# Attention steps that alternate between the two heads of a pair, in a one-core encoder layer

### What is the reference?

```python
def forgetting_attention(q, k, v, f_logit, b_f):        # q, k, v: (B, S, 512)
    q, k, v = heads(q), heads(k), heads(v)              # 8 heads, 64 wide
    log_f = jax.nn.log_sigmoid((f_logit + b_f))
    c = jnp.cumsum(log_f, axis=1).transpose(0, 2, 1)
    for qb in range(S // 128):                          # 4 query blocks
        s0, end = qb * 128, qb * 128 + 128
        logits = jnp.einsum('bhqd,bhkd->bhqk', q[:, :, s0:end], k[:, :, :end]) * scale
        logits = logits + c[:, :, s0:end, None] - c[:, :, None, :end]
        logits = jnp.where(causal, logits, neg)
        w = jax.nn.softmax(logits, axis=-1)
        outs.append(jnp.einsum('bhqk,bhkd->bhqd', w, v[:, :, :end]))

def reference(...):
    xn = rms_norm(h, g_mix)
    z = xn @ w_in                                       # 1024 x 2568
    y_a = spatial_gating(z[..., :1024], ...)            # the gMLP branch
    y_b = forgetting_attention(q, k, v, f_logit, b_f)   # from z[..., 1024:]
    h = h + concat(rms_norm(y_a), rms_norm(y_b)) @ w_out
    h = h + moe_ffn(rms_norm(h), ...)                   # top 4 of 32 experts, weights 12 MB each
    h = h + sigmoid(rms_norm(h) @ w_gate) * (p @ w_ple)
    return rms_norm(h, g_final)
```

### What does the change do?

The order of the 32 steps becomes: pair of heads, query block, head of the pair. Before every even step TensorE issues the score products of this step and the next together, one on array rows 0 to 63 into bank 0 and one on rows 64 to 127 into bank 1. They wait for `l_ready` of step n-1 now, where the single product waited for that of step n-2. Two heads are in work at once, so `Cb` gets a third buffer, and `forget_rows` and its copy are placed anew. The products, the masks, the copies and their sizes stay the same, and so does the filler of each step.

```diff
-        Cb = scr[:, 3072:4096].rearrange("p (b n) -> p b n", b=2)
+        Cb = [scr[:, 3072:3584], scr[:, 3584:4096], XS[:, 1, 512:1024]]
...
+        def head_of(n):
+            pair, m = divmod(n, 2 * NT)
+            return 2 * pair + m % 2, m // 2
...
             def cb_evac(hh):
                 act.wait_ge(S["cb_done"], hh + 1)
-                if hh >= 2:
-                    act.wait_ge(S["l_ready"], 4 * (hh - 1))
-                act.activation(Cb[:, hh % 2, :], SM6, ACT.Copy).then_inc(S["cb_ready"], 1)
+                if hh >= 3:
+                    act.wait_ge(S["l_ready"], (hh - 3) // 2 * 8 + 7 + (hh - 3) % 2)
+                act.activation(Cb[hh % 3], SM6, ACT.Copy).then_inc(S["cb_ready"], 1)
...
             for n in range(33):
-                if n % 4 == 1 and n // 4 + 1 < NH:
-                    cb_evac(n // 4 + 1)
+                if n == 0:
+                    cb_evac(1)
+                if n % 8 == 1 and n // 4 + 2 < NH:
+                    cb_evac(n // 4 + 2)
+                if n % 8 == 7 and n // 4 + 2 < NH:
+                    cb_evac(n // 4 + 2)
...
             def scores(n):
-                hh, qb = divmod(n, NT)
-                pair, r = divmod(hh, 2)
+                pair, qb = divmod(n // 2, NT)
                 if n % 8 == 0:
                     pe.wait_ge(S["unit_evac"], fill_unit("k", pair) + 1 if pair else 6)
                 if n >= 2:
-                    pe.wait_ge(S["l_ready"], n - 1)
-                mm(bank(n % 2)[:, 0:(qb + 1) * P], QK[r * HD:(r + 1) * HD, 0, pair % 2, qb * P:(qb + 1) * P],
-                   QK[r * HD:(r + 1) * HD, 1, pair % 2, 0:(qb + 1) * P], True, True).then_inc(S["s_done"], 1)
+                    pe.wait_ge(S["l_ready"], n)
+                for r in range(2):
+                    mm(bank(r)[:, 0:(qb + 1) * P], QK[r * HD:(r + 1) * HD, 0, pair % 2, qb * P:(qb + 1) * P],
+                       QK[r * HD:(r + 1) * HD, 1, pair % 2, 0:(qb + 1) * P], True, True).then_inc(S["s_done"], 1)
...
             for n in range(34):
-                if n % 4 == 1 and n // 4 + 1 < NH:
-                    forget_rows(n // 4 + 1)
+                if n < 32 and n % 2 == 0:
+                    scores(n)
+                if n == 0:
+                    forget_rows(1)
+                if n % 8 in (1, 5) and n // 8 * 2 + 3 < NH:
+                    forget_rows(n // 8 * 2 + (2 if n % 8 == 1 else 3))
                 if n < 32:
-                    scores(n)
                     fill(n)
```

More of the change, by code:

```diff
@@ L398, in _ @@
             for n in range(32):
-                qb = n % NT
+                qb = head_of(n)[1]
                 pool.wait_ge(S["l_ready"], n + 1)
@@ L535, in softmax_exp @@
             def softmax_exp(n):
-                w = (n % NT + 1) * P
+                w = (head_of(n)[1] + 1) * P
                 act.wait_ge(S["max_ready"], n + 1)
@@ L761, in transpose_probs @@
                     pe.wait_ge(S["pt_odd" if n % 2 else "pt_even"], n // 2)
-                for b in range(n % NT + 1):
+                for b in range(head_of(n)[1] + 1):
                     last = pe.transpose(bank(2 + n % 2)[:, b * P:(b + 1) * P], Pr[:, n % 2, b * P:(b + 1) * P],
@@ L767, in values @@
             def values(n):
-                hh, qb = divmod(n, NT)
+                hh, qb = head_of(n)
                 pe.wait_ge(S["pt_odd" if n % 2 else "pt_even"], n // 2 + 1)
@@ L1161, in logits @@
                     dve.wait_ge(S["p_ready"], n - 1)
-                stt(L[:, n % 2, 0:w], bank(n % 2)[:, 0:w], ctok[:, qb, hh:hh + 1], Cb[:, hh % 2, 0:w],
+                stt(L[:, n % 2, 0:w], bank(n % 2)[:, 0:w], ctok[:, qb, hh:hh + 1], Cb[hh % 3][:, 0:w],
                     ALU.add, ALU.subtract).then_inc(S["l_ready"], 1)
@@ L1166, in row_max @@
                 dve.wait_ge(S["l_masked"], n + 1)
-                dve.tensor_reduce(nmax[:, n:n + 1], L[:, n % 2, 0:(n % NT + 1) * P], AX, ALU.max, negate=True)\
+                dve.tensor_reduce(nmax[:, n:n + 1], L[:, n % 2, 0:(head_of(n)[1] + 1) * P], AX, ALU.max, negate=True)\
                     .then_inc(S["max_ready"], 1)
             def take_probs(n):
-                w = (n % NT + 1) * P
+                w = (head_of(n)[1] + 1) * P
                 dve.wait_ge(S["pt_done"], n + 1)
```

### What did one profiled run look like?

The page is one execution under the profiler, slowest core; times in us unless marked ns, Lnnn a source line. Parts: engine busy times, 40 slices in busy tenths (PEclk is TensorE's granted clock), DMA queues, the critical chain, the costliest instruction groups (busy, mean ns, idle before and its releaser), DMA issues.

```text
span 1472.8 us, 22786 instructions
## 1 busy us (share of the span) xinstructions
PE 1354.9 (92%) x8365; PEld 576.5 (39%) x8366; DVE 426.9 (29%) x1073; ACT 232.6 (16%) x400; POOL 237.7 (16%) x223
## 2 busy tenths in 40 slices
PE   6999998996999999999999999989989999999587
PEld 3455554442333343433334433323323333333243
DVE  3022354345222422223232222322222222422223
ACT  2021324120111111111111110101101110111021
POOL 1000011223111112112111121111221111111200
PEclk9999998997999999999999999999999999999889
DMA  8400122044999999999999999999999999999711
GB/s 309 174 1 1 32 115 101 15 175 156 351 409 410 375 415 413 407 374 405 415 412 414 399 401 416 412 414 418 411 406 398 379 378 415 401 416 410 259 60 43
DMA packets 90546, 453.51 MB, mean 308 GB/s; under 512 B 22144, under 2 KB 24076, under 8 KB 41272
## 3 DMA queue, kind: packets, MB, share of 16 engines
q1 hardware_dynamic: 68432, 431.94, 72.0%
q0 software_dynamic: 19584, 16.86, 5.1%
q10 hardware_dynamic: 2504, 4.36, 0.8%
HBM read 447.81 MB, written 28.57 MB: 323 GB/s over the span
## 4 chain that ended last, share of the span: by engine, by line
PE 62%; DMA 8%; DVE 7%; issue 3%; ACT 2%; SPq 1%; POOLq 0%; POOL 0%; ACTq 0%; DVEq 0%
PE PS L656 58%; DMA ring<-in_w_gu 7%; PE PS L986 2%; DVE XT L1384 1%; DVE XT L1381 1%; DVE XT L1390 1%; DVE XT L1387 1%; ACT XT L608 1%; PE PS L876 1%; PE PS L664 1%; SPq L328 1%; ACT XT L611 0%; DMA XS<-token_rows,scr 0%; DMA h<-sums 0%; DMA sums<-QK,scr 0%
## 5 line engine op out<-in xcount | busy, mean ns | idle before, releaser
L656 PE MATMUL PS<-ring,VV 128*64 128x512 f32 (+1 forms) x4096 | 578.7, 490 | 13.8 <-DMA ring<-in_w_gu 13.7
L656 PE MATMUL PS<-ring,XT 128*64 128x512 f32 (+2 forms) x2496 | 500.2, 520 | 12.4 <-ACT XT L611 12.4
L656 PEld LDWEIGHTS PS<-ring,VV 128*64 128x64 f32 (+1 forms) x4096 | 200.6, 123 | 357.5 <-issue 289.0
L656 PEld LDWEIGHTS PS<-ring,XT 128*64 128x64 f32 (+2 forms) x2496 | 195.5, 138 | 280.7 <-issue 259.1
L443 POOL DMA_INDIRECT sums<-QK,scr x64 | 100.3, 1567 | 366.3 <-ACT QK L619 332.6
L1381 DVE TENSOR_SCALAR XT<-PS 128x512 f32<-128x512 f32 x64 | 41.3, 687 | 297.7 <-PE PS L656 297.7
L1344 DVE CAST scr<-PS 128x5 bf16<-128x5 f32 x34 | 5.7, 166 | 407.5 <-PE PS L656 407.5
L608 ACT ACTIVATE XT<-XT 128x512 f32<-128x512 f32 x64 | 39.4, 631 | 512.9 <-DVE XT L1381 512.9
L426 POOL DMA_INDIRECT XS<-token_rows,scr x34 | 37.8, 1111 | 499.5 <-PE PS L876 453.5
L618 ACT ACTIVATE QK<-PS,scr 128x512 f32<-128x512 f32 x32 | 22.0, 687 | 288.2 <-PE PS L656 288.2
L986 PE MATMUL PS<-ident,XT 128*128 128x128 f32 x160 | 30.1, 303 | 31.9 <-DVE XT L1390 31.9
(11 more groups left out here) (192 smaller groups left out, 768.6 us busy)
## 6 DMA issues: line engine op xcount, KB each, us to landing
ring<-in_w_gu SPq DMA_DIRECT2D x256, 1024.0 KB, 18.9
ring<-in_w_dn SPq DMA_DIRECT2D x128, 1024.0 KB, 18.0
ring<-in_w_in SPq DMA_DIRECT2D x5, 2048.0 KB, 16.1
ring<-in_w_out SPq DMA_DIRECT2D x2, 2048.0 KB, 14.2
ring<-in_w_ple_gate SPq DMA_DIRECT2D x1, 4096.0 KB, 17.1
h<-in_x SPq DMA_DIRECT2D x4, 512.0 KB, 5.2
token_rows<-XS ACTq DMA_DIRECT2D x4, 512.0 KB, 5.5
sums<-h ACTq DMA_DIRECT2D x1, 2048.0 KB, 20.1
```

Source lines behind the costliest of these rows:

```text
L656: return pe.matmul(dst, lhsT, rhs, start=start, stop=stop, skip_group_check=shared)
```

### How fast was the old version?

| what | value |
|---|---|
| time, median of 3 runs | 1472.08 us (1472.04 to 1476.28) |
| the profiled execution's own time | 1475.03 us, span 1472.8 us |
| TensorE matmul (PE) busy | 1354.9 us, 92% of the span |
| VectorE / ScalarE / GpSimd busy | 426.9 / 232.6 / 237.7 us |
| TensorE's share of the chain that ended last | 62% |
| ring<-in_w_gu (DMA) share of that chain | 7% |
| traffic to and from HBM over the span | 323 GB/s |

### What was expected?

TensorE was taken to bound the attention stage; score steps falling from about 23.4 to 14.1 us would save 9.3 us, weighed with a 5.9 us case to 8 us, giving 1464 us, range 1459 to 1469.

### What happened to the run time?

Change in run time: -1.1%.

The change makes the kernel faster: 1458.18 us median of 4 runs (1457.59 to 1459.98) against 1472.46 us (1472.04 to 1476.28), 14.3 us less. The ratio is 0.9894, 95% interval 0.9873 to 0.9915.

A forecast was written before the change was run, and what follows sets the result against it.

The forecast's parts named there:

- The sum that forecast 8 us: Attention stage: 32 score steps of about 23.4 us become 14.1 us, saving 9.3 us, weighed down to 8 us.
- the second set of weight loads: Score pairs in the attention stage: loading weights for the second product adds about 0.15 us per pair, an estimate.
- the retreat from the sum of 9.3 us: Score steps: the full-overlap saving of 9.3 us was weighed against 5.9 us for partial overlap, giving 8 us.
- TensorE bounds the stage: Attention stage: TensorE is busy all 20.00 us from 130 to 150 us, so any saving must be TensorE time.
- its weight transfers to move along: Expert stage: transfers start as ring slots are freed, so should move along; the largest group waits 10.8 us for weights.
- Row halves overlap as column parts do: Score products of two heads: row halves overlap like column parts, so a pair costs one step plus about 0.15 us.
- the two passes of one product are adjacent and overlap with their neighbours all the same: Column-part products: overlap holds also with one product's two passes adjacent; a 64-column pass costs 0.225 us though lasting 597 ns.
- a case in which only one pass of each pair overlaps: Score pairs in the attention stage: the saving is about a quarter of 23.4 us, or 5.9 us.
- New waits are small: Attention stage: waiting for the step just before's logits adds little; the second `forget_rows` waits some 0.3 us for ScalarE's copy.
- The other side: Attention stage: row halves do not overlap and the alternating order adds waits of 0.1 us per step, giving about 1475 us.

### Why the prediction had the direction right and the saving too small

The main cause: issuing the score products of the two heads together. The attention stage, which TensorE bounds, became 14.7 us shorter (168.17 to 153.46 us), and 13.9 us of that go to it. With the new order kept and the products issued apart again, the time was that of before (ratio 0.9994, 0.9981 to 1.0006) and the stage 0.8 us shorter. The sum that forecast 8 us went wrong at three terms, each judged below: the second set of weight loads (2.3 us too dear), the neighbours of a score product (left out, 2.2 us) and the retreat from the sum of 9.3 us (1.3 us). With the 0.8 us of the new order, 8 + 1.3 + 2.3 + 2.2 + 0.8 = 14.6 us, against 14.7 us measured in the stage.

The stage itself comes apart in three measured steps, one trace each:

| what differs from the line above | attention stage | worth |
|---|---|---|
| the kernel before | 168.17 us | |
| heads alternate, third bias buffer, products issued apart | 167.39 us | 0.8 us |
| two products issued together, both on rows 0 to 63 | 161.75 us | 5.6 us |
| the second on rows 64 to 127: the change | 153.46 us | 8.3 us |

**TensorE bounds the stage, so that its time is the time: right.** It is busy 20.00 of 20 us between 130 and 150 us before and after, and the expert stage behind it keeps its 1018 us (1017.8 before, 1018.4 after) and only starts earlier. The prediction expected its weight transfers to move along, and they did.

**Row halves overlap as column parts do: right, but the price of the second weight loads was wrong.** The prediction took this from the expert stage, where a pass on 64 columns costs 0.225 us though it lasts 597 ns. It priced a pair at one score step plus 0.15 us, an estimate for the second set of weight loads, and so the saving at 9.3 us. Measured, a pair costs one step and 0.01 us: 0.42, 0.63, 0.85 and 1.06 us for the four widths, where one product took 0.41, 0.62, 0.84 and 1.05 us. The timeline of TensorE's weight loads shows why there was so little to add. First the two loads of one product before, then the four of a pair after:

```profile
229.56 0.29 PEld L656 LDWEIGHTS PS<-QK 64*128 64x128 f32 x2
```

```profile
104.92 0.30 PEld L664 LDWEIGHTS PS<-QK 64*128 64x128 f32 x4
```

Four loads on two row halves take 0.30 us, as two on one half take 0.29 us. With both products on one half the pair of 512 columns took 1.91 us instead of 1.06. A mean pair takes 0.74 us, so the measured saving of this term is 23.4 - 16 x 0.74 = 11.6 us, and the forecast was 2.3 us short here.

The prediction also said that the two passes of one product are adjacent and overlap with their neighbours all the same. No row shows the order in which passes are queued. What the trace shows is the order of their starts. Only two of the four passes of the widest pair, which starts at 104.92 us, run in the stretch from 104.95 to 105.20 us, together 0.70 us long:

```profile
104.92 0.70 PE L664 MATMUL PS<-QK 64*128 64x512 f32 x2
```

With both products on one half only one pass runs at that place. The two that run together are therefore one of each product.

The Trainium skill, in TensorEngine Tiling (Array Packing), Key Properties, says that different tiles (parts of the array) can load weights and multiply in parallel. The 0.30 us for four loads and the 0.01 us by which a pair exceeds one product agree. The Trainium skill, in TensorE: Matmul & The Clock Gate, Part 3, puts each further tile at about 4 ns; the step of 0.01 us is the finest that these rows resolve.

**The sum went only over the score steps: wrong, a term was left out.** A product on 64 rows between products on the full array also costs its neighbours time, and the change has 16 such places fewer. The timeline after the change shows both kinds of neighbourhood side by side, since its odd iterations have no score product:

```profile
85.67 3.70 PE L664 MATMUL PS<-XT,ring 128*128 128x512 f32 x8
89.21 0.27 PE L771 MATMUL PS<-ident,scr 128*128 128x128 f32 x1
89.32 0.33 PE L664 MATMUL PS<-VV,scr 128*128 128x64 f32 x2
89.49 3.65 PE L664 MATMUL PS<-XT,ring 128*128 128x512 f32 x8
92.98 0.38 PE L771 MATMUL PS<-ident,scr 128*128 128x128 f32 x2
93.20 0.33 PE L664 MATMUL PS<-VV,scr 128*128 128x64 f32 x2
93.46 0.92 PE L664 MATMUL PS<-QK 64*128 64x384 f32 x4
```

The same value product takes 0.26 us up to the start of a score product (93.20 to 93.46), but 0.17 us up to that of the filler (89.32 to 89.49). The filler takes 3.49 us behind a value product (89.49 to 92.98) and 3.54 us behind a score product (85.67 to 89.21). That is 0.14 us for each place, 16 x 0.14 = 2.2 us. With 11.6 us this makes 13.8 us, and the difference between the stage with the products apart (167.39 us) and together (153.46 us) is 13.93 us.

The score steps hold a further cost of this kind, which was in the 11.6 us but not seen as what it is. Each 128 columns add 0.21 us to a score step (0.41 to 1.05 us over four widths), so 0.20 us of every step is no streaming. Two steps of one head issued together, with no overlap possible, save 0.18 and 0.19 us of it per pair. With the 0.14 us of the neighbours, halving the changes is worth 16 x 0.33 = 5.3 us. The kernel that did only this, in the old order of heads, took 6.4 us less in the stage and 6.8 us less in all (4.3 to 9.3), and with both products on one row half in the new order it was 5.6 us. So over a third of the gain needs no second row half.

The Trainium skill, in TensorEngine Tiling (Array Packing), Key Properties, says that "Changing tiling mode (not just tile) drains the TensorE". The 0.33 us saved for each round trip to 64 rows agree in kind. That a drain is what fills this time is not shown by a run; the runs show that it goes with the number of changes.

The weight loads show a part of it. These are the loads for the value product, for the score products behind it and for the filler behind those, in the trace after the change:

```profile
93.09 0.30 PEld L664 LDWEIGHTS PS<-VV,scr 128*128 128x128 f32 x2
93.46 0.30 PEld L664 LDWEIGHTS PS<-QK 64*128 64x128 f32 x4
94.31 0.30 PEld L664 LDWEIGHTS PS<-ring,XT 128*128 128x128 f32 x2 [0.55 <-issue]
```

The value product multiplies from 93.20 us on, so its load began 0.11 us ahead, while the pass before was running. The score products multiply from 93.46 us on and the filler from 94.31 us on: at both changes the first load begins only with its own pass. A wait for another engine is not the reason: in the kernel before, every second filler only continues a sum and waits for no engine, and it takes 3.54 us (89.59 to 93.13), as does one that starts a sum (84.52 to 88.06). How much of the 0.33 us these late loads make up was not tried.

**The retreat from 9.3 to 8 us: wrong.** The prediction weighed its full-overlap sum against a case in which only one pass of each pair overlaps (5.9 us), although its own rows of quarter-array products, 0.059 us for a pass of 256 columns that lasts 381 ns, already showed more overlap than that. This case did not occur, and its weight, together with the two points above, put the measured 14.3 us outside the range, whose fast end stood for a saving of 13 us.

**New waits are small: right.** The wait of the joint scores for the logits of the step before shows no time, and the first `forget_rows` of the second head cost 0.26 us where 0.3 was expected. The other side, no overlap and new waits, about 1475 us, came nowhere near: the order by itself was worth 0.8 us in the right direction. What makes up this 0.8 us was not tried further. The exchange of waits is about 0.2 us of it: the filler ahead of the wait for an exponential took 3.19 us up to the transposes (173.92 to 177.11) instead of 2.68, and with the new order and the products apart the first score step, which is followed by the wait for the bias, took 0.76 us (73.11 to 73.87) instead of 0.41.

**A trap in the comparison.** The spans of the first two traces differ by 17.2 us. Of this, 2.7 us came from one execution of the kernel before, in which the granted clock fell to 0.50 between 240 and 242 us; another trace of the same kernel has 1.00 there and is as long in the attention. The medians differ by 14.3 us, which fits the stage.

### What carries over to other kernels?

Price a small product between large ones by the start of the work behind it minus its own start, and then look at its neighbours too: products on 64 rows, spread one by one between products on the full array, cost 0.34 us each here beyond their columns, and grouping them paid even where they could not overlap. Two products on different row halves, into different banks, issued next to each other, cost what one of them costs. Before a difference of spans is explained, compare the granted clock in both traces stage by stage.

### What did the runs show of the hardware that was not expected?

- Weight loads overlap across row halves as the products do: four in 0.30 us on two halves, two in 0.29 us on one half.
- The overlap of two products on different row halves is complete: 1.06 us for two products of 512 columns, against 1.91 us on one half.
- At a change between the full array and 64 rows, in either direction, the first weight load began only with its own pass (93.46 and 94.31 us), while the load of the value product, which follows another product on the full array, began 0.11 us ahead of its pass (93.09 against 93.20).
- A product on 64 rows costs about 0.20 us beyond its columns inside its own step and 0.14 us in the products around it.
- The half clock behind the attention began at different places of the work in traces of the same kernel: between 240 and 242 us in one, and not before 248 us in the other. From the first spatial product to the first expert product the two differ by 2.7 us.
